# The end of a decoder step on one core: earlier loads of the output tiles, a new order of scalings and squares, sums of squares in two parts

### What is the reference?

```python
def rmsnorm(x, g):
    y = x * lax.rsqrt(jnp.mean(x * x, axis=-1, keepdims=True) + EPS)
    return y * g

x = x + m @ w_o                                           # (576, 2048)
x = x + jnp.square(jax.nn.relu(rmsnorm(x, g_mlp) @ w_up)) @ w_down
y = rmsnorm(x, g_final)                                   # 512 + 64 rows of 2048
```

### What was edited?

GpSimd issues the load of output tiles 0 to 7 ahead of the store of the last but one unit's result, no longer behind it and the residual load. ScalarE scales four tiles ahead of the last unit's eviction (`c11_out`), two before the squares, two among them and two behind; tiles 8 to 11 are scaled by VectorE. The sum over the partitions is taken in two parts, `sqsum` into bank 4 and the last square into bank 7, added on VectorE; so the ring for the output tiles has six banks in place of seven.

```diff
-            return c, t, rows, (0, 1, 2, 3, 5, 6, 7)[n % 7]
+            return c, t, rows, (0, 1, 2, 3, 5, 6)[n % 6]
@@ GpSimd
+            def out_load(q, n, j):
+                pool.wait_ge(S["prod_done"], 8 * PLAIN + PRODUCTS * (SUMS + PARTS * GROUPS - 1) + j)
+                for h in range(2):
+                    pool.wait_ge(S[f"f_stored{h}"], 32 * (4 * GROUPS + 12 + (4 - h if q else 2)))
+                pool.dma_start(xo[q][:, 0:n, :], x2_d[8 * q:8 * q + n].rearrange("k p t -> p k t")).then_inc(S[f"x2_back{q}"], 16)
             for g in range(GROUPS):
                 for d in range(1, PARTS):
+                    if d == PARTS - 1 and g == GROUPS - 1:
+                        out_load(0, 8, 1)
                     if d == PARTS - 1 and g < GROUPS - 1:
                         block_load(g + 1, 0)
                     x2_put(g, d - 1)
...
-            last = 8 * PLAIN + PRODUCTS * (SUMS + PARTS * GROUPS - 1)
-            for q, (b, j) in enumerate(((8, 1), (6, 2))):
-                pool.wait_ge(S["prod_done"], last + j)
-                for h in range(2):
-                    pool.wait_ge(S[f"f_stored{h}"], 32 * (4 * GROUPS + 12 + (4 - h if q else 2)))
-                pool.dma_start(xo[q][:, 0:b, :], x2_d[8 * q:8 * q + b].rearrange("k p t -> p k t")).then_inc(S[f"x2_back{q}"], 16)
+            out_load(1, 6, 2)
@@ ScalarE
             act.wait_ge(S["x2_back0"], 16)
-            for m in range(8):
+            for m in range(4):
                 out_scale(m)
             act.wait_ge(S["prod_done"], 8 * PLAIN + PRODUCTS * end - 2)
...
             c11_out(end - 1, 1)
-            act.wait_ge(S["x2_back1"], 16)
-            for m in range(8, 12):
+            for m in range(4, 6):
                 out_scale(m)
             act.wait_ge(S["x_part"], 2)
             act.activation(Ft[1][:, 0, 0:HALF], xo[1][:, 6, 0:HALF], ACT.Square).then_inc(S["sq_ready"], 1)
             act.wait_ge(S["x_part"], 3)
             act.activation(Ft[1][:, 1, :], xo[1][:, 7, :], ACT.Square).then_inc(S["sq_ready"], 1)
+            for m in range(6, 8):
+                out_scale(m)
             act.wait_ge(S["x_part"], 4)
             act.activation(Ft[1][:, 0, HALF:], xo[1][:, 6, HALF:], ACT.Square).then_inc(S["sq_ready"], 1)
+            act.wait_ge(S["x2_back1"], 16)
+            for m in (12, 13):
+                out_scale(m)
             act.wait_ge(S["root_in"], 3)
             act.activation(st5[2][:, 0:TT], st5[1][:, 0:TT], ACT.Sqrt).then_inc(S["root_done"], 1)
-            for m in (12, 13):
-                out_scale(m)
@@ VectorE
+            dve.wait_ge(S["x2_back1"], 16)
+            for m in range(4):
+                x = xo[1][:, m, :]
+                dve.tensor_scalar(x, x, gfin[:, 8 + m:9 + m], None, ALU.mult).then_inc(S["x_scaled_dve"], 1)
             v, r, q = (st5[j][:, 0:TT] for j in (1, 2, 3))
             dve.wait_ge(S["sq_summed"], 3)
-            seq(dve.tensor_scalar(st5[1][:, 0:4], PS[:, 4, 0:4], 1.0 / D, EPS, ALU.mult, ALU.add))
-            dve.tensor_scalar(st5[1][0:NS, 4:5], PS[0:NS, 4, 4:5], 1.0 / D, EPS, ALU.mult, ALU.add).then_inc(S["root_in"], 1)
+            dve.tensor_scalar(st5[1][:, 0:4], PS[:, 4, 0:4], 1.0 / D, EPS, ALU.mult, ALU.add)
+            seq(dve.tensor_scalar(st5[1][0:NS, 4:5], PS[0:NS, 4, 4:5], 1.0 / D, EPS, ALU.mult, ALU.add))
+            dve.wait_ge(S["sq_summed"], 4)
+            for rows, col in ((P, slice(0, 4)), (NS, slice(4, 5))):
+                total = st5[1][0:rows, col]
+                ins = dve.scalar_tensor_tensor(out=total, in0=PS[0:rows, 7, col], scalar=1.0 / D, in1=total,
+                                               op0=ALU.mult, op1=ALU.add)
+            ins.then_inc(S["root_in"], 1)
@@ TensorE
             def turn_out(n):
-                pe.wait_ge(S["x_scaled_out"], 4 * c + 4)
-                if n >= 7:
-                    pe.wait_ge(S["yn_dve" if n % 2 == 0 else "yn_act"], (n - 7) // 2 + 1)
+                if c == 2:
+                    pe.wait_ge(S["x_scaled_dve"], 4)
+                else:
+                    pe.wait_ge(S["x_scaled_act"], (4, 8, 8, 12)[c])
+                if n >= 6:
+                    pe.wait_ge(S["yn_dve" if n % 2 else "yn_act"], (n - 6) // 2 + 1)
...
-            pe.wait_ge(S["sq_ready"], KT + PARTS + 2)
-            for t in range(TT):
-                rows = P if t < 4 else NS
-                part = slice(P * t, P * t + rows)
-                pe.matmul(PS[0:rows, 4, t:t + 1], sqsum[:, part], onesm[:, 0:1], start=True, stop=False)
-                ins = pe.matmul(PS[0:rows, 4, t:t + 1], Ft[1][:, 0, part], onesm[:, 0:1], start=False, stop=True)
-            ins.then_inc(S["sq_summed"], 1)
+            for q, squares in enumerate((sqsum[:], Ft[1][:, 0, :])):
+                if q:
+                    pe.wait_ge(S["sq_ready"], KT + PARTS + 2)
+                for t in range(TT):
+                    rows = P if t < 4 else NS
+                    ins = pe.matmul(PS[0:rows, 4 + 3 * q, t:t + 1], squares[:, P * t:P * t + rows], onesm[:, 0:1],
+                                    start=True, stop=True)
+                ins.then_inc(S["sq_summed"], 1)
```

More of the change, by code:

```diff
@@ L316, in build @@
             blk_loaded0 blk_loaded1 blk_loaded2 blk_loaded3 blk_loaded4 blk_loaded5 blk_loaded6
-            x_part x_scaled_out y_turned yn_act yn_dve y_stored""".split()
+            x_part x_scaled_act x_scaled_dve y_turned yn_act yn_dve y_stored""".split()
         S = {n: sem(n) for n in names}
@@ L1209, in out_scale @@
                 x = xo[m // 8][:, m % 8, :]
-                act.activation(x, x, ACT.Copy, scale=gfin[:, m:m + 1]).then_inc(S["x_scaled_out"], 1)
+                act.activation(x, x, ACT.Copy, scale=gfin[:, m:m + 1]).then_inc(S["x_scaled_act"], 1)
             act.wait_ge(S["x2_back0"], 16)
-            for m in range(8):
+            for m in range(4):
                 out_scale(m)
```

### Where does the old version spend its time?

How to read it: one execution, slowest core, us unless ns; L and a number is a source line. 1 busy time by engine, 2 the same in 40 slices (tenths; PEclk the granted TensorE clock), 3 DMA queues, 4 the chain that set the end, 5 groups by cost and what they waited for, 6 DMA issues and landing times.

```text
span 3165.4 us, 56576 instructions
## 1 busy us (share of the span) xinstructions
PE 3062.7 (97%) x22411; PEld 2957.2 (93%) x22411; DVE 1915.5 (61%) x2277; ACT 1088.3 (34%) x1478; POOL 416.0 (13%) x681
## 2 busy tenths in 40 slices
PE   7999999999999999999999999999999989899897
PEld 6999998888888889999999999999999989899897
DVE  5222423545555555443368887878878777777875
ACT  3111322333333333122134333333343343533444
POOL 2720113211111100000000000000010010101000
PEclk7999998999999999999999999999999999999998
DMA  6354554333333333444423444535365364644544
GB/s 180 80 139 118 147 149 111 88 96 98 97 99 91 96 96 112 124 117 133 134 91 121 145 149 129 156 122 158 124 219 167 131 229 162 219 141 146 211 165 169
DMA packets 394394, 431.91 MB, mean 136 GB/s; under 512 B 19309, under 2 KB 349613, under 8 KB 390990
## 3 DMA queue, kind: packets, MB, share of 16 engines
q1 hardware_dynamic: 350694, 266.42, 29.3%
q0 software_dynamic: 43568, 163.65, 15.4%
HBM read 345.24 MB, written 92.73 MB: 138 GB/s over the span
## 4 chain that ended last, share of the span: by engine, by line
PE 81%; DVE 7%; DMA 5%; issue 3%; ACT 2%; POOL 0%; DVEq 0%; SPq 0%; POOLq 0%; ACTq 0%
PE PS L1919 36%; PE PS L2290 33%; PE PS L2132 3%; DMA b<-in_w_down_dram 2%; DVE ring_lo L1531 2%; PE PS L2125 2%; PE PS L2237 1%; ACT ring_hi L1057 1%; PE PS L2111 1%; DMA hid_r<-ffn_scratch 1%; PE PS L1953 1%; DMA xn<-in_x_sample_dram 1%; DMA x_scratch<-ffn_out 1%; PE PS L2113 1%; PE PS L1999 1%
## 5 line engine op out<-in xcount | busy, mean ns | idle before, releaser
L1919 PE MATMUL PS<-movA_hi,w_hi 128*128 128x288 f32 x2464 | 547.7, 304 | 7.4 <-DVE w_lo L1254 2.3
L1919 PE MATMUL PS<-movA_lo,w_hi 128*128 128x288 f32 x2464 | 530.8, 297 | 0.0
L1919 PE MATMUL PS<-movA_hi,w_lo 128*128 128x288 f32 x2464 | 530.7, 297 | 0.0
L2290 PE MATMUL PS<-hid_r,ring_hi 128*128 128x288 f32 x1984 | 500.6, 299 | 13.4 <-DVE ring_lo L1531 13.4
L2290 PE MATMUL PS<-a_hi,ring_hi 128*128 128x288 f32 x1488 | 444.1, 298 | 19.0 <-DVE a_lo L1777 7.2
L2290 PE MATMUL PS<-s_hi,ring_hi 128*128 128x288 f32 x1488 | 440.4, 296 | 7.6 <-DVE ring_lo L1531 7.6
L2290 PE MATMUL PS<-a_lo,ring_hi 128*128 128x288 f32 x1488 | 442.5, 297 | 0.0
L2290 PE MATMUL PS<-a_hi,ring_lo 128*128 128x288 f32 x1488 | 441.0, 296 | 0.0
L2290 PE MATMUL PS<-s_hi,ring_lo 128*128 128x288 f32 x1488 | 438.5, 295 | 0.0
L1919 PEld LDWEIGHTS PS<-movA_hi,w_hi 128*128 128x128 f32 x2464 | 399.2, 191 | 27.3 <-issue 21.5
L1919 PEld LDWEIGHTS PS<-movA_hi,w_lo 128*128 128x128 f32 x2464 | 400.4, 190 | 0.0
(11 more groups left out here) (349 smaller groups left out, 4878.5 us busy)
## 6 DMA issues: line engine op xcount, KB each, us to landing
b<-in_w_up_dram SPq DMA_DIRECT2D x64, 1024.0 KB, 5.7
b<-in_w_down_dram SPq DMA_DIRECT2D x64, 1024.0 KB, 6.5
raw<-in_w_in_dram SPq DMA_DIRECT2D x64, 512.0 KB, 5.0
raw<-in_w_in_dram SPq DMA_DIRECT2D x29, 1024.0 KB, 5.7
ffn_scratch<-ffn_out POOLq DMA_DIRECT2D x32, 576.0 KB, 3.5
x_tile<-x_scratch POOLq DMA_DIRECT2D x32, 576.0 KB, 7.0
x_scratch<-ffn_out POOLq DMA_DIRECT2D x62, 288.0 KB, 5.5
raw<-in_w_o_dram SPq DMA_DIRECT2D x16, 1024.0 KB, 6.0
```

The costliest lines, as they stand in the source:

```text
L1919: ins = pe.matmul(dst[:, h, :], w, x[:, k, HALF * h:HALF * h + HALF], start=first and j == 0 and a == 0, stop=last and j == len(ks) - 1 an ...
L2290: ins = pe.matmul(dst, w, x[:, k, :], start=j < 4 and k == 0 and a == 0, stop=k == 7 and a == 2, skip_group_check=j >= 4)
```

### What were the times without the change?

| what | value |
| --- | --- |
| time, median of 3 (lowest, highest) | 3157.82 us (3157.62, 3161.19) |
| the profiled execution: its own time, and its span | 3166.92 us, 3165.4 us |
| TensorE matmuls, busy | 3062.7 us (97%), x22411 |
| VectorE, ScalarE, GpSimd busy | 1915.5, 1088.3, 416.0 us |
| mean granted TensorE clock | 0.978 |

### Did it help?

Run time stayed within half a per cent, down by 0.27%.

| | before | after |
| --- | --- | --- |
| median of 16 runs (lowest, highest), us | 3160.54 (3157.62, 3166.29) | 3152.23 (3149.33, 3156.87) |
| the profiled execution: its time, its span, us | 3166.92, 3165.4 | 3154.39, 3152.9 |
| TensorE matmuls, busy, us | 3062.7 | 3056.1 |

The ratio is 0.9973, with a 95% interval of 0.9966 to 0.998: 8.3 us faster, between 6.3 and 10.7. More runs moved the median of before from 3157.82 to 3160.54 us.

What follows compares the result with a forecast made beforehand. ScalarE's late last square was taken to hold up the sums and root, then stores set the end. The root coming 8.5 us sooner is the whole gain: 3157.8 - 8.5 = 3149.3 us, within 3145.5 to 3154.5.

Steps and rivals of the forecast that it cites:

- The size: Whole kernel: 8.5 us faster, from 3157.8 to 3149.3 us, within 3145.5 to 3154.5; chance of faster by over 0.2% 0.72.
- ScalarE is late, and its last square holds the sums: Behind the last down-projection unit: last product matmul starts at 3132.94, first sum of squares only at 3141.16, after ScalarE's square.
- The earlier load as the source of the room: First output tiles: load waits only for the first of seven products, about 3114, so 5 us sooner.
- before 3129: ScalarE's first four scalings (2.8 us) fit before 3129, ahead of the last unit's eviction.
- the forecast's other side: Last unit's residual load and store, behind 2.3 MB, delay final adds and squares beyond the 8.5 us: 3161 us; slower 0.03.
- near 3131: Second load of output tiles: starts later, behind the store and residual load, but still lands near 3131.
- The sums at the full clock: TensorE's sums of squares: without idle time before them the clock stays at 2.4 GHz, about 2.1 us against 4.1.
- at most 0.76 us each: Four scalings moved to VectorE: at most 0.76 us each, ending about when the sums do, 3136.7.
- The distance from the root to the end stays: From the root at 3146.98 to the end: stays 18.4 us, as stores fill the DMA engines at 349 GB/s.

### Why the prediction came out right, and which of its steps missed

The main cause of the gain is the order of ScalarE's work: four scalings ahead of the last unit's eviction in place of eight, and the next ones between and behind the squares in place of ahead of them. The kernel before with that order alone (and the ring of six banks that came with it) took 3154.81 us against 3161.26, and the stretch from the last product's end to the end of the program fell from 32.2 to 25.25 us, 6.95 of the 9.85 us that the whole change took off it. The earlier load alone gave nothing (3161.15 us against 3161.92, stretch 32.3 us). The remaining 2.9 us belong to the earlier load and VectorE's four scalings together: without the one or the other the stretch was longer by 1.2 or by 1.45 us. The split of the sums was worth nothing (22.35 us with and without), where VectorE's scalings ended as late as the undivided sums, 4.0 us behind the last product. The stretches are read from one trace each. The times of whole runs bear out the order (3.5 to 10.4 us faster with it alone) and that the load alone brings nothing that they can show, but they cannot tell the smaller shares from nothing. VectorE's scalings were not tried in the old order.

- **The size.** Forecast: 8.5 us faster, 3149.3 us, from 3145.5 to 3154.5. Measured: 3152.23 against 3160.54 us, 8.3 us faster (6.3 to 10.7). The time itself is 2.9 us above the forecast, 2.7 of them because more runs moved the median of before from 3157.82 to 3160.54 us.
- **What bounds the end: ScalarE is late, and its last square holds the sums.** Right. The last square ended 7.8 us behind the last product before and 1.2 after; the forecast was 1.1.
- **The earlier load as the source of the room.** The forecast told the gain as beginning with it. The runs show that the load only helps once the order is changed: alone, it brings the tiles 4.3 us sooner against the last product, but the small store now queued behind it lands late, and ScalarE, whose square overwrites what that store reads, waits 5.3 us for it. So the eight scalings end only 1.8 us sooner, and that is given back waiting 1.86 us for the second load, with four scalings still ahead of the squares. In the whole change the same wait is 4.47 us; the first four scalings ended at 3130.2 on the clock of the trace before, where the forecast had "before 3129".
- **The residual and store pushed so late that the gain is lost (the forecast's other side).** It did not come to that: behind the 2.3 MB the residual took 10.6 us from issue to landing in place of 6.0, and was there 5.5 us ahead of the last product's end.
- **The second load "near 3131".** Missed. It landed 2.2 us behind the last product's end, which is 3135.5 on the clock of the trace before; forecast was 2.2 us ahead of it. The store that the second load waits for went into the same queue behind 2.3 MB, and took 9.7 us from issue to landing in place of 2.8; the load could be issued only then. VectorE's scalings so ended 4.05 us behind the last product in place of 3.5, and the root came 5.8 us behind the last product where 5.3 was forecast. The Trainium skill, "DMA: Bandwidth & Descriptors", section "Two DMAs through the same engine are not ordered", says that within one queue of a DMA engine descriptors start in order; these landings agree with it: the large load landed at 3122.2, and the two parts of the store, issued behind it, near 3123.0 and 3123.6.
- **The sums at the full clock.** Right: 20 sum matmuls took 2.2 us at a granted clock of 1.00, the 2.4 GHz level, against 4.1 us at 0.50. The reason given, that the clock stays up without the idle time, did not hold: the clock fell to 0.50 right behind the sums, with TensorE busy all along, and with the new order alone the sums ran at 0.97 although TensorE had been idle for 2.2 us ahead of them. So this step's size came right by luck in part. The 16 transposes behind the sums took 3.5 us, and 2.0 us at a granted clock of 1.00 in the run with tiles 12 and 13 scaled behind the root. The output rows behind them did not wait, so it cost the end nothing that the traces show.
- **VectorE's scalings "at most 0.76 us each".** They took 0.45 (four in 1.81 us), against 0.67 on ScalarE. The Trainium skill, "VectorE: DVE Perf Modes", section "Mode 2×_2P — use both read ports for one tensor", says that a float32 operation on one tensor in SBUF runs at twice the rate of one on two tensors; here a `tensor_tensor` of the same 128x576 takes about 0.77, 1.7 times the 0.45, which roughly agrees. At 0.76 each the root would have come about 1.2 us later still (an estimate, 4 x 0.31).
- **"The distance from the root to the end stays" at 18.4 us (the root is done when VectorE starts its first output row).** Missed, to the good: it became 16.6. The end follows the first output store, not the root: from that store to the end it was 15.7 to 16.3 us in all eight traces. Before, four scalings stood between the square root and ScalarE's first output row, and the first store came 2.15 us behind the root; with two of them moved ahead it comes 0.8 us behind. With these two put back behind the root, the stretch grew by 1.2 us at an equally early root.

The misses on the root (0.5 us late) and on the distance (1.8 us short) together make the stretch 22.35 us where the forecast came to 23.7; the times of whole runs, with an interval of 4.4 us, cannot tell these two apart. By the traces the gain is 9.85 us and by the medians 8.3, so that 8.3 lies this near to 8.5 is partly luck.

### What carries over to other kernels?

Where one engine working in order stands between the last product and the end, look first at what it does ahead of the operations that others wait for: moving scalings behind an eviction and the squares brought 7 us, where bringing their data 4 us sooner brought none. A large load put ahead of a small store in one queue can delay everything that waits on the store, here another load by way of a semaphore and an operation that overwrites what is being stored, so follow both to their landing. Where stores fill the DMA engines to the end, as here, look at what stands ahead of the first store.

### What did the runs show of the hardware?

TensorE's clock fell without idle time. After the change TensorE was busy from the last product on, first with 8 transposes and then with 20 matmuls of one column; the granted clock was 1.00 through those and 0.63, then 0.50 from 3133.4 on. With ScalarE's order alone it stayed at 1.00 through 2.2 us of idle time, was 0.97 through the sums and then fell to 0.50 as well. Why it fell is not shown. With two scalings put behind the root it stayed up for the 16 transposes, and was down (0.54) behind 2.8 us of idle time, while the output rows were being made. TensorE's last 56 transposes took 8.0 us there, against 6.3, and yet from the first store to the end it was 15.9 us as in the other traces. The window of the lower clock (stretch, length, busy times of PE, PEld, DVE, ACT and POOL, granted clock, DMA share, GB/s):

```profile
3139.20:3141.00 1.80, 1.80 (x10) 1.80 (x10) 0.00 (x0) 1.67 (x3) 0.00 (x0) 0.54 0.60 224
```

The store in the queue behind the 2.3 MB load took 9.7 us from issue to landing (10.1 with the early load alone), and 2.8 us without that load ahead of it.
